# A hybrid streaming encoder layer: the output stage written out, routing done by groups inside it, and the first expert weights loaded from its own program

**Profiler page.** The page is one execution under the profiler, slowest core; times in us unless marked ns, Lnnn a source line. Parts: engine busy times, 40 slices in busy tenths (PEclk is TensorE's granted clock), DMA queues, the critical chain, the costliest instruction groups (busy, mean ns, idle before and its releaser), DMA issues. The chain is left out here.

```text
span 3924.0 us, 78271 instructions
## 1 busy us (share of the span) xinstructions
PE 3663.6 (93%) x30263; PEld 2196.5 (56%) x30264; DVE 1619.3 (41%) x3477; ACT 966.5 (25%) x1735; POOL 236.0 (6%) x346
## 2 busy tenths in 40 slices
PE   7999997999999999979999989956999999999988
PEld 4444446888888888855555655434333333333333
DVE  1222223767676767667777533352111111111117
ACT  2222221333333333315555411110000000000003
POOL 0000001000000000001011000000000000000005
PEclk9999998999999999979999999977999999999999
DMA  5122212000000000011211332205657666744328
GB/s 221 54 72 72 72 58 60 10 10 18 10 18 10 18 10 18 10 28 61 57 55 55 132 126 89 86 23 209 275 198 298 241 257 258 280 178 171 151 106 310
DMA packets 145510, 430.21 MB, mean 110 GB/s; under 512 B 30696, under 2 KB 73840, under 8 KB 132976
## 3 DMA queue, kind: packets, MB, share of 16 engines
q1 hardware_dynamic: 126736, 359.27, 24.6%
q0 software_dynamic: 11616, 42.21, 3.0%
q10 hardware_dynamic: 6912, 25.17, 1.7%
HBM read 750.99 MB, written 78.27 MB: 211 GB/s over the span
## 5 line engine op out<-in xcount | busy, mean ns | idle before, releaser
L2763 PE MATMUL e_H<-e_w,e_xT 128*64 128x512 f32 x1536 | 685.7, 600 | 17.1 <-DMA e_w<-in_moe_w 13.8
L2764 PE MATMUL e_H<-e_w,e_xT 128*64 x1536 | 685.5, 600 | 0.0
L296 PE MATMUL fp<-f_w,f_xT 128*128 128x512 f32 (+1 forms) x1360 | 533.1, 547 | 10.1 <-DMA f_w<-in_w_in 9.7
L715 PE MATMUL rp_pa<-r_xT,w_rwkv 128*128 128x128 f32 x3808 | 483.4, 281 | 11.3 <-DMA r_xT<-scratch_xT 11.3
L715 PEld LDWEIGHTS rp_pa<-r_xT,w_rwkv 128*128 128x128 f32 x3808 | 449.4, 193 | 46.3 <-issue 35.1
L2763 PEld LDWEIGHTS e_H<-e_w,e_xT 128*64 128x64 f32 x1536 | 207.9, 138 | 432.3 <-issue 405.6
L296 PEld LDWEIGHTS fp<-f_w,f_xT 128*128 128x128 f32 x1360 | 244.7, 200 | 262.4 <-issue 260.7
L2782 PE MATMUL e_Y<-e_w,e_gT 128*64 128x512 f32 x768 | 339.8, 595 | 1.0 <-DMA e_w<-in_moe_w 1.0
L2783 PE MATMUL e_Y<-e_w,e_gT 128*64 x768 | 339.8, 595 | 0.0
L2782 PEld LDWEIGHTS e_Y<-e_w,e_gT 128*64 128x64 f32 x768 | 101.3, 137 | 197.2 <-issue 189.6
L2764 PEld LDWEIGHTS e_H<-e_w,e_xT 128*64 128x64 f32 x1536 | 207.9, 138 | 0.2
(11 more groups left out here) (410 smaller groups left out, 5234.4 us busy)
## 6 DMA issues: line engine op xcount, KB each, us to landing
e_w<-in_moe_w SPq DMA_DIRECT2D x288, 2048.0 KB
scratch_ypad<-e_y ACTq DMA_DIRECT2D x48, 512.0 KB, 2.7
scratch_xT<-f_xT SPq DMA_DIRECT2D x17, 512.0 KB
r_xT<-scratch_xT SPq DMA_DIRECT2D x17, 512.0 KB, 3.6
scratch_h<-m_h SPq DMA_DIRECT2D x17, 512.0 KB, 2.6
z_h<-scratch_h SPq DMA_DIRECT2D x17, 512.0 KB
f_x<-in_x_prompt SPq DMA_DIRECT2D x16, 512.0 KB, 3.7
c_v<-in_cache_fox_v SPq DMA_DIRECT2D x4, 2048.0 KB, 12.9
```

The lines of the kernel that those rows point to most:

```text
L296: mm = eng.matmul(out, xT[:, slot, k, :], w[:, k, a:a + n], start=(k == 0), stop=(k == KD - 1))
L715: mm = eng.matmul(pre_bank(bank)[:, f * P:(f + 1) * P], w[:, d, (i + f) * P:(i + f + 1) * P], xT[:, slot, d, :], start=(d == 0), stop=(d = ...
L2763: eng.matmul(out[lower, :], xT[:, s, k, lower], w[:, SECOND, k, :], start=on, stop=off)
L2764: mm = eng.matmul(out[upper, :], xT[:, s, k, upper], w[:, bass.ds(place, 1), k, :], start=on, stop=off)
```

**Starting point.**

- median of three runs: 3921.42 us (3918.68 to 3926.62)
- the profiled execution: 3925.78 us, span on the chip 3924.0 us
- PE busy: 3663.6 us (93% of the span)
- DVE, ACT, POOL busy: 41%, 25%, 6%
- the slices of the page: PE busy tenths: `7999997999999999999979999989956999999999988`
- the slices of the page: PE clock tenths: `9999998999999999979999999977999999999999`

**Task.**

```python
m = jnp.concatenate([ry, fy], axis=-1) @ lp['w_out']          # ry, fy: 512 columns each
x = layer_norm(ALPHA * x + m, lp['ln1_g'], lp['ln1_b'])       # this is h
x = layer_norm(ALPHA * x + grouped_moe(x, router_w, router_b, ...), ...)

def grouped_moe(h, ...):
    scores = sigmoid(hf @ router_w)                           # 2080 frames, 32 experts
    sel = (scores + router_b).reshape(n, N_GROUPS, EXPERTS_PER_GROUP)
    g_idx = argmax(top_k(sel, 2)[0].sum(-1))                  # best of 4 groups
    eidx = g_idx * EXPERTS_PER_GROUP + top_k(sel[g_idx], 2)[1]  # two experts of that group
    gate = take_along_axis(scores, eidx); gate = gate / gate.sum(-1)
    ...  # frames sorted by expert, each expert's frames padded to whole blocks
    y = (silu(hb @ w1[e]) * (hb @ w3[e])) @ w2[e]             # for every block
```

**Patch.**

`route` and `dispatch` are gone as blocks; their work is inside `mix`. The loop of `mix` is written out tile by tile. Where DVE did routing for all 17 tiles at once, it now does it for groups of tiles (`ROUTED`: tiles 0 to 4, 5 to 9, 10 to 13, 14 and 15, 16), the first three groups behind a tile's LayerNorm (`behind`), the last two after all tiles. The numbers of the half blocks are worked out with blocks on partitions and turned by three small matmuls, ahead of the frame list. SP issues the first four expert loads (`w1` and `w3` of both halves of block 0) from `mix`, and POOL the first two gathers; the buffers for them are parts of `fy`, `rows_in` and `shared1`, which are no longer needed then. The core of the diff:

```diff
+            for t in (0, 1):
+                turn_f(t)
+                product_of_ry(t)
+                product_of_f(t)
+            eng.wait_ge(weights_loaded, 48)
+            for t in range(TILES):
+                turn_h(t)
+                if t + 2 < TILES:
+                    turn_f(t + 2)
+                    product_of_ry(t + 2)
+                scores(t)
+                for n, (lo, hi) in enumerate(ROUTED):
+                    if COUNTS[n][0] is SC and t == hi:
+                        ranks(n)
+                if t + 2 < TILES:
+                    product_of_f(t + 2)
+            ranks(LAST - 1)
+            ranks(LAST)
...
+            def behind(t):
+                if t == 0:
+                    prepare()
+                for n, (lo, hi) in enumerate(ROUTED[:LAST - 1]):
+                    if t == hi + 1:
+                        bases(n)
+                        if n < LAST - 2:
+                            eng.wait_ge(counted, n + 1)
+                            places(lo, hi)
+                    if t == hi:
+                        choose(n)
+                        gates(lo, hi)
...
+            for t in range(TILES):
+                tile(t)
+                if t + 2 < TILES:
+                    gate_f(t + 2)
+                if t < NT:
+                    behind(t)
+            choose(LAST - 1)
+            eng.wait_ge(counted, LAST - 1)
+            places(*ROUTED[LAST - 2])
+            choose(LAST)
+            bases(LAST - 1)
+            bases(LAST)
...
+            first_row, second_row = expert_loads(sp, io, keep)
+            sp.wait_ge(blocks_known, 1)
+            hold(sp, keep["e_sp_held"])
+            first_row(0, 0, "w1")
+            second_row(0, "w1")
+            first_row(0, 0, "w3")
+            second_row(0, "w3")
...
+            eng.wait_ge(frames_known, 1)
+            for s in (0, 1):
+                gather_frames(eng, io, keep, s, keep["frame_of"][:, s:s + 1])
...
-            at(eng.tensor_tensor(in_row[:, :, :], count[:, :].unsqueeze(1).broadcast_to([P, N2, P]),
-                                 partf[:, 1, :].unsqueeze(2).broadcast_to([P, N2, P]), ALU.is_equal))
...
+            for a, b in PIECES:
+                eng.tensor_tensor(in_block[:, a:b, :], count[:, 0:HALF_BLOCKS].unsqueeze(1).broadcast_to([P, b - a, HALF_BLOCKS]),
+                                  half_block[:, a:b].unsqueeze(2).broadcast_to([P, b - a, HALF_BLOCKS]), ALU.is_equal)\
+                   .then_inc(marked, 1)
...
             mix(nc, io, keep)
-        route(nc, io, keep)
-        dispatch(nc, io, keep)
-        experts(nc, io, keep)
+            experts(nc, io, keep)
```

More of the change, by code:

```diff
@@ L2215, in mix @@
[L2215 to L2288, removed]
-                                        w[1][:, c, half * 512:(half + 1) * 512], start=False, stop=(c == PAIRS - 1))
-                mm.then_inc(*mpe.done("m"))
-            def tile(t, slot, j):
-                eng.wait_ge(*dve.after("out", t))
-                for half in (0, 1):
-                    eng.wait_ge(*act.after(f"hT{half}", t - 1))
-                    for k in range(4):
-                        c = 4 * half + k
-                        mm = eng.transpose(HT[half][:, k * P:(k + 1) * P], h[:, slot, c * P:(c + 1) * P], ident)
-                    mm.then_inc(*pe.done(f"hT{half}"))
-                eng.wait_ge(*act.after("hT1", t))
-                eng.wait_ge(*act.after("score", t - 1))
-                for c in range(KD):
-                    mm = eng.matmul(SC[:, 0:EXPERTS], hT[:, c, :], rw[:, c, :], start=(c == 0), stop=(c == KD - 1))
-                mm.then_inc(*pe.done("score"))
-            eng.wait_ge(keep["w_out_loaded"], 32)
-            ahead_over_tiles(eng, product, tile, (weights_loaded, 48))
@@ L2403, in _ @@
         @block.scalar
         def _(eng):
-            eng.activation(score[:, :, :], keep["logits"][:, :, :], ACT.Sigmoid).then_inc(scored, 1)
-        @block.tensor
-        def _(eng):
-            eng.wait_ge(picked, 1)
-            cols = NT * EXPERTS
-            for s, (rows, tiles) in enumerate(((P, slice(0, NT)), (NEW, slice(NT, TILES)))):
-                n = (tiles.stop - tiles.start) * EXPERTS
-                rhs = both[0:rows, tiles, :].rearrange("p t e -> p (t e)")
-                eng.matmul(before[s][:, 0:n], keep["before"][0:rows, :], rhs, start=True, stop=True)
-                eng.matmul(total[s][:, 0:n], keep["ones"][0:rows, :], rhs, start=True, stop=True).then_inc(ranked, 1)
+            mact.begin(eng)
@@ new lines, in copy_score @@
+            def copy_score(t):
+                eng.wait_ge(*pe.after("score", t))
+                eng.copy(keep["logits"][:, t, :], SC[:, 0:EXPERTS]).then_inc(*act.done("score"))
+                for lo, hi in ROUTED:
+                    if t == hi - 1:
+                        eng.wait_ge(*act.after("score", t))
+                        eng.activation(score[:, lo:hi, :], keep["logits"][:, lo:hi, :], ACT.Sigmoid).then_inc(scored, 1)
+            copy_f(0)
+            copy_f(1)
+            deviation(0)
@@ L2581, in _ @@
-            at(eng.tensor_copy(keep["block_place"][:, :], bf[:, :]))
-            at(eng.tensor_scalar(keep["block_place"][:, :], keep["block_place"][:, :], 1, None, ALU.bitwise_and))
-            eng.wait_ge(placed, 1)
-            at(eng.tensor_copy(keep["frame_of"][:, :], frames[:, 0:BLOCKS]))
-        @block.tensor
-        def _(eng):
-            eng.wait_ge(marked, 1)
-            for n in range(N2):
-                rows = P if n < 2 * NT else NEW
-                mm = eng.matmul(frames[:, 0:BLOCKS], in_row[0:rows, n, :], in_block[0:rows, n, :],
-                                start=(n == 0), stop=(n == N2 - 1))
-            mm.then_inc(placed, 1)
```

622 lines of the change are left out of this document (380 added, 242 removed).

**After the run.** The kernel now needs 1.7% less time.

The changed kernel took **3854.69 us** (median of 4 runs, 3852.64 to 3860.47), the kernel before 3921.97 (4 runs, 3918.68 to 3926.62): a ratio of 0.9829, with a 95% interval of 0.9814 to 0.9843. The prediction was 3852, with 3846 to 3858 as its own range. The profiled execution of the changed kernel has a span of 3853.7 us; the one of before had 3924.0. (TensorE's busy tenths on the page of the kernel before are `7999997999999999979999989956999999999988`, 40 digits; the row in the table of the time before has three 9s too many.)

A forecast was written before the change was run, and what follows sets the result against it. TensorE was taken to bound the output stage; in the next 100 us nothing was full, one step waited for another. Gains 20.9 + 45.9 + 2.5 = 69.3 off 3921.4 gave 3852 us, range 3846 to 3858.

The forecast's parts named there:

- the two stretches: Output stage, 20.9 us won, and the gap from its last product to the first expert product, 45.9 won.
- The wait term: Output stage: scores behind a long product no longer wait for ACT's copies in 15 of 16 tiles; 12.6 us won.
- the falls: Output stage: seven TensorE clock falls behind 4.2 us of short runs go once these are split; 11.9 us won.
- The three group ranks: Output stage, TensorE: two small matmuls (0.6) behind a wait for ACT's copy (0.6) per group; 3.6 us lost.
- a clock that still falls: Rival, output stage: share of short work sets the falls, so seven stay; +11.9 us, 3864; chance 0.13.
- code that starves TensorE: Rival, output stage: written-out code pauses TensorE for issue, 17.5 us at the nearest price, 3870; chance 0.05.
- Routing on DVE: Output stage: heaviest tile has 16.6 us of DVE work, under TensorE's 17, so grouped routing is hidden.
- The terms behind T: DVE steps after the output stage's last product ends (T): numbers at T+26.0, first load T+28, frame list T+31.2.
- The frame matmuls: 34 matmuls behind the frame list, run in pairs at 0.44 us a pair, ending at T+40.0; bounds T+35.5 and T+47.4.
- The gather: Frame rows fetched before the experts: issued at T+41.8 without barrier, landing 8.5 us later at T+50.3.
- the fast one: Rival, frame path: matmuls end with the marks (-4.5) and the gather takes its median (-3.7); 3844; chance 0.08.
- the slow one: Rival, frame path: matmuls one after the other (+7.4), gather slow as before (+3.7); 3863; chance 0.14.

The follow-up runs named there:

- routing_behind: Changed kernel with choices, ranks and places of the first three groups moved behind the last tile and all gates at the very end; 3887.92 us.
- loads_late: Changed kernel with the four early weight loads issued as SP's first instructions in the experts' program instead of the output stage's program; 3867.39 us.
- Scores_next: Changed kernel with a tile's router products (scores) again directly behind that tile's turning, ahead of the next turning and row products; 3882.87 us.
- before_again: The kernel before, unchanged, profiled once more to see the spread between executions; its output stage began at 2282.56 us.

**Why the prediction was right, and where it was not.**

**The bound and the two stretches** were read rightly: nearly all of the gain lies in the output stage and in the gap. Of the 43.3 us of the gap routing_behind gives 33.8 back, and loads_late 5.7, each by itself; what the removed barriers and the turned block numbers are worth no run separates. That the sum is only 1.0 us off is partly luck, for its errors cancel: 4.8 us ahead of the stage and 4.6 in it, 2.6 lost and 0.5 won up to the gated rows, 6.3 lost behind them. The 4.8 and the 6.3 stood at nothing in the forecast.

**The order on TensorE.** The wait term (12.6) measured 12.0, the falls (11.9) 12.3, and both come back when the order is undone (10.9 in the 15 tiles and 11.4). The three group ranks were put at 3.6 and cost 3.2 (3 x 1.06): the wait was 0.37 each, not 0.6. The rest of the 4.6 us by which the stage beat the forecast is mostly the tile, 16.84 us instead of 17.04: some 3.0 in 15 tiles. The two rivals, a clock that still falls and code that starves TensorE, can be put away: no fall, and no wait for issue in the stage.

The rule on straight code of the Trainium skill ("Runtime: NRT & Kernel Launch", "Instruction fetch mechanics") is not contradicted: the written-out stage has no pause. Scores_next shows that the gain is not from leaving the loop either: written out, but in the old order, the stage takes 310.1 us against 311.14.

**Routing on DVE** is hidden as said; the heaviest stretch has no tile that waits for DVE. The terms behind T were each 0.1 to 0.7 too long: h 7.2 for 7.9, places 3.3 for 3.8, the choices 4.8 and 3.8 for 4.9 and 4.0. First load T+26.7 for T+28.

**The frame matmuls** came out near the lower bound: 5.71 us for 68 rows, half the array each, ending at T+35.9 for T+40.0.

**The gather** is the step that failed: 8.5 us from issue to landing, "without barrier", and the programs' change under its cover. It took 15.7 until the transposes. Two things were missing. First, the gathers were early enough to lie beside the loads for nearly their whole length, not for 7 us: 11.3 and 13.1 us instead of the 4.6 to 5.1 with empty queues. The first landed at 2612.23, the second at 2615.61, just behind the last packets of the loads (2614.5); so of my signs of being wrong the last, a gather that lands behind all loads, came true for one of the two. Since the path up to the gather was 4.0 us quicker than forecast, and turn and copies took 2.8 us for 3.4, the error of 7.2 shows as only 2.6 at the first product. Of the two rivals on the frame path, the fast one had the matmuls right and the slow one the gather.

On the sharing I had used the Trainium skill ("DMA: Bandwidth & Descriptors", "Queues, rings and completion order") for a rival sum, with half of the rate for the gathers. The rule stands and my use of it was wrong: the queues do take turns packet by packet, 143 against 142 packets in 6 us, but a packet of the gather held 3.6 KB on average and one of the weights 14.5 KB, so the gathers got a fifth of the bytes.

**The second product** waits no more: 3.0 for the 2.5 forecast.

**"Its buffers only lie elsewhere, at no cost"** was wrong by 6 us: the four blocks. There the second half's `w1` stands behind 6 MB in SP's queue. In the first of these blocks it is issued at the same place of the block as before (2874.45, and 2950.76 in the kernel before, 76.3 apart; the blocks stand 76.6 apart), the queue moves bytes at the same pace, yet TensorE waits 5.3 us for it and not 3.2. Taking it ahead of `w3` removes that wait, which shows that the place in the queue matters; why the same queue delivers it 2 us later with these buffers stays open.

**The 4.8 us ahead of the stage** come from the stage of the recurrent heads, whose code the change leaves as it is: the first matmuls behind a wait for DVE are slowed in some tiles and not in others. TensorE's groups there, in the profiled execution of before and in that of after:

```profile
L779 PE MATMUL rp_pa<-r_ar,r_bt 64*64 64x128 f32 x480 | 23.6, 354 | 25.4 <-DVE r_ar L1249 25.4
```

```profile
L780 PE MATMUL rp_pa<-r_ar,r_bt 64*64 64x128 f32 x480 | 16.6, 274 | 25.5 <-DVE r_ar L1250 25.5
```

The windows of this stretch (from 700 to 1650 us), again of before and of after, show the granted clock as the third figure from the end:

```profile
700.00:1650.00 950.00, 914.40 (x15693) 830.96 (x15693) 640.03 (x1053) 302.31 (x523) 40.70 (x45) 0.98 0.05 14
```

```profile
700.00:1650.00 950.00, 908.84 (x15762) 824.10 (x15761) 645.08 (x1056) 304.27 (x527) 40.69 (x45) 1.00 0.05 14
```

In before_again the matmuls take 315 ns each, in the eleven variants of the changed kernel 274 to 314. So it varies from one execution to another of the same kernel (315 and 354 before, 274 and 309 in the two traces without the drain alone). Whether it also has to do with the change stays open: all twelve starts of the stage in the changed kernel and its variants lie ahead of both in the kernel before, and scores_next, with a mean of 314 ns, still starts 3.9 us ahead of before_again.

**What to carry to other kernels.**

Put short runs on TensorE between long products; here that took away both the waits and the slowed products behind them, 24 us in the stage. And order one queue by when each load is needed: in the changed kernel 2 MB in the wrong place cost some 2 us at each of four blocks (26.2 us over the usual in the mean of nine traces, 18.2 in three with the other order; the kernel before, with the old order, had 19.4 and 19.7), and early loads that delay a small transfer in front of them can give back what they win.

**What I had not expected of the hardware.**

- The same matmuls behind the same wait ran at a mean of 354 ns in one execution of the kernel before and 315 in another, and at 274 to 314 in those of the changed kernel and its variants.
